# Gated-recurrence stage: the small transposes go to another PSUM bank, and VectorE takes the output squares one tile later

### Which function is being tuned?

```python
# GLA: 4 heads, 128 key columns in all
log_a = log_sigmoid(g_lr @ gate_w + gate_b) / TAU
cum = cumsum(log_a, axis=chunk);  total = cum[last]
upd = (k * exp(total - cum)).T @ v            # per chunk
S = exp(total) * S + upd                      # state, chunk by chunk
o = q @ S;  o = rmsnorm(o, norm_w) * silu(z)
# SSD: 4 heads of 64
xs, B, C = split(silu(causal_conv4(xbc) + conv_b))
dt = softplus(dt + dt_bias);  cum = cumsum(dt * a)
upd = B.T @ (exp(total - cum) * dt * xs)
S = exp(total) * S + upd
y = C @ S + d_skip * xs
y = rmsnorm(y * silu(z), norm_w)
```

### Which lines change?

The two small transposes (q and the low-rank gate input) go to the free half of `B[3]`, whose first half holds the transposed C; the wait on `o_ready` moves from them to the read-out, and the transposes of C wait for `q_ready`. On VectorE the squares of tile t-1 are taken in step t, between the first half of the softplus of tile t (up to `soft_in`) and its second half (`log_decay`); after the last tile they stand at the end as before.

```diff
             def turn_small(t, pt):
                 pe.wait_ge(taken[0], t + 1)
                 pe.wait_ge(taken[3], t + 1)
-                need(pe, o_ready, t)
-                pe.transpose(B[0][:, 0:P], QKV[pt][:, 0:GLA_K], ident[:])
-                pe.transpose(B[0][0:RANK, P:2 * P], XB[pt][:, XBC:XBC + RANK], ident[:]).then_inc(small_turned, 1)
+                pe.transpose(B[3][:, BR:BR + P], QKV[pt][:, 0:GLA_K], ident[:])
+                pe.transpose(B[3][0:RANK, BR + P:BR + 2 * P], XB[pt][:, XBC:XBC + RANK], ident[:]).then_inc(small_turned, 1)
...
             def turn_C(t):
                 pe.wait_ge(xbc_ready, t + 1)
+                pe.wait_ge(q_ready, t + 1)
...
             def read_out(t):
                 pe.wait_ge(CT_ready, t + 1)
-                pe.wait_ge(q_ready, t + 1)
+                need(pe, o_ready, t)
...
-                    act.copy(lrT[:], B[0][0:RANK, P:2 * P]).then_inc(small_ready, 1)
-                    act.copy(qT[:], B[0][:, 0:P]).then_inc(q_ready, 1)
+                    act.copy(lrT[:], B[3][0:RANK, BR + P:BR + 2 * P]).then_inc(small_ready, 1)
+                    act.copy(qT[:], B[3][:, BR:BR + P]).then_inc(q_ready, 1)
...
                 dve.scalar_tensor_tensor(mag[:], neg[:], -1.0, neg[:], ALU.mult, ALU.max).then_inc(soft_in, 1)
+
+            def log_decay(t):
                 dve.wait_ge(ln_ready, t + 1)
                 dve.scalar_tensor_tensor(soft[:], neg[:], 0.0, mag[:], ALU.max, ALU.add)
                 dve.drain()
                 dve.tensor_tensor(la[:], soft[:], rate[:], ALU.mult).then_inc(la_ready, 1)
+
+            def square_out(u, pu):
+
+                dve.wait_ge(o_ready, u + 1)
+                dve.tensor_tensor(o[:, BR:], o[:, BR:], sq[:, BR:], ALU.add)
+                dve.drain()
+                dve.scalar_tensor_tensor(o[:, BR:], o[:, BR:], 0.5, G2[pu][:, BR:], ALU.mult, ALU.mult)
+                dve.drain()
+                dve.tensor_tensor(sq[:], o[:], o[:], ALU.mult)
...
+                dve.tensor_copy(ms[:, 0:1], ms[:, 0:1]).then_inc(ms_ready, 1)
...
                 if m:
                     softplus(t, pt)
+                    if not (isinstance(t, int) and t == 0):
+                        square_out(t - 1, 1 - pt)
+                    log_decay(t)
                     convolve(t, ht, pt)
...
-                if m:
-
-                    dve.wait_ge(o_ready, t + 1)
...
-                    dve.tensor_copy(ms[:, 0:1], ms[:, 0:1]).then_inc(ms_ready, 1)
+                if m and not pr:
+                    square_out(t, pt)
```

More of the change, by code:

```diff
@@ L3314, in softplus @@
                 dve.tensor_tensor(la[:], soft[:], rate[:], ALU.mult).then_inc(la_ready, 1)
+            def square_out(u, pu):
[5 more added lines that the diff above has]
+                dve.tensor_tensor(sq[:], o[:], o[:], ALU.mult)
+                dve.drain()
+                dve.tensor_reduce(ms[:, 0:4], heads(sq[:, 0:BR], 4), AX, ALU.add)
+                dve.tensor_reduce(ms[:, 4:5], sq[:, BR:], AX, ALU.add)
+                dve.drain()
+                dve.tensor_scalar(ms[:, 0:4], ms[:, 0:4], 1.0 / GLA_V, 1e-6, ALU.mult, ALU.add)
+                dve.tensor_scalar(ms[:, 4:5], ms[:, 4:5], 1.0 / BR, 1e-6, ALU.mult, ALU.add)
+                dve.drain()
+                dve.tensor_copy(ms[:, 0:1], ms[:, 0:1]).then_inc(ms_ready, 1)
             def convolve(t, ht, pt):
```

### Where does the old version spend its time?

One profiled execution on the slowest core, in us unless ns is written; L12 is line 12 of the kernel. 1 busy time (PEld: TensorE's weight loads), 2 busy tenths in 40 slices (PEclk: granted clock), 3 DMA queues, 4 the chain that ended last, 5 costly groups with the idle time before them and its releaser, 6 DMA issues. The chain is left out here.

```text
span 4864.5 us, 68578 instructions
## 1 busy us (share of the span) xinstructions
PE 4324.6 (89%) x25175; PEld 3600.8 (74%) x25232; DVE 2582.0 (53%) x5011; ACT 1319.1 (27%) x2626; POOL 598.9 (12%) x585
## 2 busy tenths in 40 slices
PE   8999788888599986999997997899979799799879
PEld 6777577777477766888886886777768677677667
DVE  4344434344366665777764334777743443576733
ACT  3222212222222221111112113666631211222211
POOL 0000011111100002333331110000000011011100
PEclk9999899999799998999998998999989999999989
DMA  3111311111333332111122324310033423322233
GB/s 129 55 60 60 126 45 59 58 58 59 137 122 132 129 116 69 47 45 37 38 98 83 113 108 144 122 36 18 10 115 132 148 104 129 124 86 92 93 116 116
DMA packets 218307, 434.14 MB, mean 89 GB/s; under 512 B 36419, under 2 KB 90436, under 8 KB 218022
## 3 DMA queue, kind: packets, MB, share of 16 engines
q1 hardware_dynamic: 218150, 432.08, 25.9%
HBM read 248.40 MB, written 146.93 MB: 81 GB/s over the span
## 5 line engine op out<-in xcount | busy, mean ns | idle before, releaser
L236 PE MATMUL rp_pj<-rp_w_high,rp_hT_high 128*128 128x512 f32 (+1 forms) x640 | 239.9, 384 | 26.9 <-DVE rp_w_low L228 14.1
L236 PE MATMUL fp_pj<-fp_w_high,fp_hT_high 128*128 128x512 f32 (+2 forms) x640 | 220.1, 358 | 31.1 <-DMA fp_ident<-const_ident 21.8
L2518 DVE TENSOR_SCALAR_CACHE_REDUCE fa_sm<-fa_sc 128x512 f32<-128x512 f32 (+2 forms) x320 | 194.3, 609 | 92.6 <-PE fa_sc L2359 81.1
L237 PE MATMUL rp_pj<-rp_w_low,rp_hT_high 128*128 128x512 f32 (+1 forms) x640 | 234.1, 375 | 0.0
L236 PE MATMUL hg_pj<-hg_w_high,hg_hT_high 128*128 128x512 f32 x512 | 211.0, 412 | 15.7 <-DVE hg_w_low L228 15.7
L237 PE MATMUL fp_pj<-fp_ahead_w_low,fp_hT_high 128*128 128x512 f32 (+2 forms) x640 | 217.4, 354 | 0.0
L236 PE MATMUL rc_pj<-rc_w_high,rc_hT_high 128*128 128x512 f32 (+1 forms) x512 | 191.7, 382 | 23.3 <-DMA rc_ident<-const_ident 12.6
L237 PE MATMUL hg_pj<-hg_w_low,hg_hT_high 128*128 128x512 f32 x512 | 206.1, 403 | 0.0
L2373 PE MATMUL fa_tp<-fa_ident,fa_sm 128*128 128x128 f32 x1088 | 175.1, 282 | 31.3 <-DVE fa_pT_low L178 14.6
L2466 ACT CAST fa_pT_high<-fa_tp 128x512 fp32r<-128x512 f32 (+1 forms) x288 | 161.1, 560 | 147.2 <-PE fa_tp L2373 144.9
L178 DVE TENSOR_TENSOR fa_pT_low<-fa_tp,fa_pT_high 128x512 fp32r<-128x512 f32 (+1 forms) x288 | 188.8, 656 | 13.2 <-ACT fa_pT_high L2466 12.9
(11 more groups left out here) (560 smaller groups left out, 11264.6 us busy)
## 6 DMA issues: line engine op xcount, KB each, us to landing
rw_given<-rw_packed_dram SPq DMA_DIRECT2D x48, 512.0 KB, 4.1
rc_back<-rc_XB SPq DMA_DIRECT2D x48, 336.0 KB
rw_packed_dram<-rp_M SPq DMA_DIRECT2D x48, 256.0 KB, 2.6
rp_M<-rp_U SPq DMA_DIRECT2D x16, 728.0 KB, 4.7
hg_xt<-in_x SPq DMA_DIRECT2D x16, 512.0 KB, 3.9
kept_x_high_dram<-hg_hT_high SPq DMA_DIRECT2D x16, 512.0 KB, 3.6
kept_x_low_dram<-hg_hT_low SPq DMA_DIRECT2D x16, 512.0 KB, 4.4
sw_hT_high<-kept_x_high_dram SPq DMA_DIRECT2D x16, 512.0 KB, 3.6
```

The source lines that it names most:

```text
L236: pe.matmul(out, hT.high[:, kc, :], high[:, kc, lo:hi], start=kc == 0, stop=False)
L237: pe.matmul(out, hT.high[:, kc, :], low[:, kc, lo:hi], start=False, stop=False)
L2518: dve.tensor_scalar(sm[:, to:to + cols], bank_of(slot)[:, 0:cols], 0.0, NEG, ALU.add, ALU.max, accum_out=tops[:, four, c:c + 1]).then_inc( ...
```

### How fast was the old version?

| what | us |
|---|---|
| whole launch, three runs | 4866.67, 4876.76, 4877.98; median 4876.76 |
| the profiled execution's own time; its span | 4866.29; 4864.5 |
| one step of the recurrences (output squares of one tile, start to start: 4216.77, 4244.30, 4271.89) | 27.53, 27.59 |
| TensorE, VectorE busy in the 28 us from 4244 | 25.75, 19.79 |
| granted TensorE clock there | 1.00 of full speed |
| the copy `lrT` starts; the copy of `o` ahead of it ends | 4217.33; 4216.75 |
| VectorE's output squares of a tile, first start to last end | 4216.77 to 4219.81 |
| VectorE's softplus up to `soft_in`; wait for ScalarE's logarithm | 4219.73 to 4220.79; 2.05 |
| GpSimd's five wide operations, first start to last end | 4221.22 to 4225.15 |
| DMA moves in 2.5 us slices from 4215 | 69, 195, 158, 64, 147, 367 GB/s |
| the nine shift transfers are issued | 4215.05 to 4221.05 |

### Faster or slower?

Run time stayed within half a per cent, down by 0.43%.

The changed kernel takes 4852.27 us (median of 6 runs, 4842.19 to 4854.89) against 4871.72 us for the kernel before (6 runs, 4863.90 to 4877.98): ratio 0.9957, 95% interval [0.9941, 0.9973]. The profiled execution took 4851.39 us. The predicted time was 4868 us, range 4855 to 4879. The two medians are 19.5 us apart, the two profiled executions 14.9 us; in a second set of 20 runs the kernel before took 4867.5 us, only 15.2 more than the changed kernel.

The account below looks back on a forecast made before the run. TensorE was taken to bound the stage: removing two waits gives 1.25 us a step, most given back at the convolution, leaving 14 times about 0.5, 7 us. Predicted 4868 us, range 4855 to 4879.

Parts of the forecast that it names:

- the two waits behind it: Transposes (hence ScalarE's low-rank copy) waiting for the output copy, 0.59 us; decay sums waiting for the log decay, 0.66 us.
- one term of its sum: At the convolution: its start, tied to the shifted copies landing near 4224, would come only 0.5 us earlier.
- TensorE bounds the stage, and two of its idle stretches are attacked: Recurrence stage: TensorE busy 25.75 of 28 us; only its idle stretches, in 14 tile-projecting steps, can be saved.
- Removing both waits is worth 1.25 us a step: Ahead of the low-rank copy and the decay sums: both waits go, 1.25 us a step, 17.5 us in all.
- its second term: TensorE's decay sums waiting for the log decay: 9.3 us over 14 tiles, 0.66 each, would go.
- The shifted copies will stop the convolution: At the convolution, which needs the shifted copies: most of the 1.25 us a step would be given back.
- The copies land near 4224, so the convolution starts only about 0.5 us earlier: Shifted copies, last issued at 4221.05, were estimated to land near 4224; the convolution started at 4224.49 before.
- GpSimd's later work costs the convolution 1 to 1.5 us more: GpSimd's wide operations start about 1.8 us later, fall on VectorE's convolution and may lose 1 to 1.5 us.
- The stretch of over 2 us that would have made the kernel slower: GpSimd holding the convolution back over 2 us a step, updates 1 us later: about 4891 us; slower, chance 0.04.
- The weighted input comes 0.8 us later than before, against a slack of 1.2, so a step shrinks by 0.4, perhaps 0.9: Ahead of the state updates: weighted input near 4236.7 instead of 4235.88, updates near 4237.1; 14 times about 0.5 us.
- the failed step: The estimate that shifted copies land near 4224, so the convolution starts only 0.5 us earlier.
- the prediction's 7 us off its base: Whole launch: 14 steps of the recurrences, each about 0.5 us shorter, give 7 us.

### Why the direction was right and the size wrong

The main cause of the 0.43% is VectorE's new order. (A step's length below is the mean of the 14 steps that also project a tile.) Before, each step of the recurrences began with a chain through VectorE (output copy, squares 3.0 us, softplus, the logarithm's 2.05 us, decay), and TensorE idled ahead of the decay sums, 1.10 us a step on its weight-load rows. With the squares behind the first half of the softplus they fill the wait for the logarithm, and the decay ends 5.3 us after the output copy instead of 7.8: with this order alone (there the decay ends 6.0 us after the output copy) a step fell from 27.65 to 26.67 us and the launch to 4857.19 us, ratio 0.9976 [0.9966, 0.9986]. With the transposes moved as well a step takes 26.45 us and the launch 4852.27 us, ratio 0.9957 [0.9941, 0.9973]. The intervals of the two launches overlap, so the share of each part is read from the steps.

The prediction had this mechanism and the two waits behind it, and sized one term of its sum wrong: how much earlier the convolution would start.

- **TensorE bounds the stage, and two of its idle stretches are attacked: right for both parts together.** In the changed kernel TensorE waits for neither the output copy ahead of the transposes nor the decay. (It waits longer for the copy of the low-rank input, 7.3 us instead of 4.8 over 14 steps.) That each pays by itself would have been false: with the transposes moved alone the copy of the low-rank input came 0.69 us earlier, and the decay sums waited 0.69 us longer (1.35 us a step instead of 0.66 by the matmul's rows), because the decay still ended 7.8 us after the output copy. Steps stayed at 27.38 to 28.00 us, but for three longer ones. The transposes pay only behind the new order.
- **Removing both waits is worth 1.25 us a step: too small, in its second term.** The wait for the decay was taken as 0.66 us from the matmul's idle time, whose start is a modelled end of a pipelined matmul. The weight load of the same line idled 15.4 us in the same 14 steps of the kernel before, 1.10 each, and removing the wait gave 0.98:

```profile
PEld rc_b L3148 <- DVE rc_la L3314: 15.4, 14, 1.2
```

  With the wait for the shifted copies moved behind the convolution's first two operations, or with three of GpSimd's five wide operations left out, a step took 26.0 us. That is 27.65 minus 26.0, 1.65 us a step, the most that any run here gained; it is close to 0.69 and 0.98 added.
- **The shifted copies will stop the convolution: right.** VectorE waits for them in all 14 steps, 18.3 us in all.
- **The copies land near 4224, so the convolution starts only about 0.5 us earlier: the step that failed.** Counted from the end of the output copy, the convolution started after 7.7 us in the kernel before. The estimate gives 7.25; in the changed kernel it is 6.4 to 6.5 from the fifth of the 14 steps on, 1.25 us earlier. The estimate was read from one step, the first of the 14, in coarse slices of the DMA traffic. In that step the last transfer was issued at 4221.05, 4.30 us after the output copy; in a later step of the kernel before it was 4331.23, 3.76 after the copy's end at 4327.47, and the convolution came 3.96 us behind the issue:

```profile
4331.23 0.81 SPq L248 DMA_DIRECT2D rc_back<-rc_XB  x1
...
4335.19 1.48 DVE L3318 TENSOR_TENSOR rc_conv<-rc_XB,rc_taps 128x768 f32<-128x768 f32 x1
```

  In the changed kernel VectorE waits and goes on 2.7 us after the start of that issue in every step, so a later step gives 3.76 + 2.7 = 6.46 us, what was measured. The first step gives 7.0; 7.5 were measured, because there the last issue itself came 0.5 us later than before. From the end of that 0.81 us issue it is 1.9 us. By the Trainium skill, "DMA: Bandwidth & Descriptors", section "Anatomy of one DMA — SWDGE (gpsimd) path", a transfer issued through GpSimd has a fixed part of about 2.0 us, most of it the receipt of the last write. The 1.9 us here are close to it, though these transfers run within SBUF and are issued by SyncE; no run here shows what they consist of.
- **GpSimd's later work costs the convolution 1 to 1.5 us more: right, about 1.1 measured.** From the convolution's start to the weighted input it was 11.4 us before and is 12.5 now; with three of GpSimd's five wide operations left out it was 11.5 to 11.6. The stretch of over 2 us that would have made the kernel slower did not come. The Trainium skill, "SBUF — State Buffer", section "SBUF: two separate sides", says that VectorE with two inputs in SBUF and GpSimd reading SBUF take turns for whole instructions. The trace of the changed kernel agrees in that operations of both are lengthened while they overlap: 768-column operations of VectorE take up to 1.49 us instead of 0.96 and 256-column ones of GpSimd 1.27 and 1.46 instead of 0.73 and 0.78.
- **The weighted input comes 0.8 us later than before, against a slack of 1.2, so a step shrinks by 0.4, perhaps 0.9: wrong by the failed step.** Counted from the output copy, it came about 0.2 us earlier (12.5 - 11.4 = 1.1 us longer, 1.25 earlier started). Before, the updates started 1.25 us after the weighted input was ready; in the changed kernel, where they wait for it, 0.13 us after:

```profile
4346.16 0.42 DVE L3348 TENSOR_TENSOR rc_wx<-rc_conv,rc_wgt 128x256 f32<-128x256 f32 x1
...
4347.83 0.70 PE L3167 MATMUL rc_b<-rc_QKV,rc_kd 64*128 64x256 f32 x2
```

```profile
4370.15 0.42 DVE L3370 TENSOR_TENSOR rc_wx<-rc_conv,rc_wgt 128x256 f32<-128x256 f32 x1
...
4370.70 0.69 PE L3167 MATMUL rc_b<-rc_QKV,rc_kd 64*128 64x256 f32 x2 [0.29 <-DVE rc_wx L3370]
```

  With the slack of 1.1 us that this leaves, the sum is 1.2 to 1.3 us; measured 1.20. The prediction's own sum with 1.25 in place of 0.5 is 1.2 + 1.25 - 1.3 = 1.15 us. Of the 1.65 us only 0.45 were given back, not most of it.
- **The range missed by 3 us**, 4852.27 against a lower end of 4855. Fourteen steps at 1.20 instead of 0.5 us are 10 of the 16 us between the predicted and the measured time. The base is 5 more, 4876.76 us in three runs and 4871.72 in six. The medians fell by 2.6 us more than the 16.8 of the steps; and the prediction's 7 us off its base would be 4869.8, not 4868. A gain of over 0.3% had been given a chance of 0.26.

### What carries over to other kernels?

Read a periodic stage in several of its periods before a margin is taken from it: in the kernel before, the first of the 14 steps issued its last transfer 4.30 us after the output copy and the later ones mostly 3.65 to 3.77, and that half microsecond is most of the 0.75 by which the forecast of the convolution's start missed. When two waits lie in a row on one chain, ask of each what becomes of its gain if it alone is removed; here one half of the change was worth nothing, the other 0.98 us a step and both 1.20. Here independent work, the squares, was worth moving into VectorE's wait for ScalarE's logarithm; where it pushed GpSimd's work, onto the convolution, was part of its price.

### What did the runs show of the hardware?

With the transposes moved alone, TensorE's weight load idled about 1.8 us ahead of the decay sums in each step, and in 3 of the 14 the granted clock then fell from 1.00 to 0.50 of full speed, from 2.4 to 1.2 GHz; in the first of them that lost 1.7 us, and these steps took 29.1 us instead of 27.6. With waits of about 1.1 us, as before the change, no step did so. Why it was these three steps stays open; no run was made for it. In the changed kernel SyncE's issue of one shift transfer took 1.29, 1.22 and 1.47 us in the first three such steps and 0.80 later, as in all steps before the change. With the transposes moved alone it was 1.12, 1.25 and 1.40 us in the same three steps, and with VectorE's order changed alone 0.80 in all, so it came with the moved transposes. Why is open.
